# Chunks of x behind the fifth weight slot, roots ahead of requests, the output tail in another order, and the first feed-forward block made chunk by chunk

## The chip, the cores and the metric

The kernel runs on all 8 NeuronCores of one Trainium2 chip (two dies of four cores), one program, without exchange between the cores. Times are device microseconds of the slowest core. Each core has TensorE (PE), VectorE (DVE), ScalarE (ACT), GpSimd (POOL) and SyncE (SP), and 16 DMA engines that all queues share.

## What is computed

One layer of a diffusion backbone, for 8192 prompt tokens and 4096 latent tokens of width 1024. Each core gets 1536 tokens (12 chunks of 128). Cut to its steps:

```python
def _layer(x, mod, ...):                       # mod: 9 rows of w_ada, from silu(c)
    hh = _rms(x, g_norm[0]) * (1 + mo(1)) + mo(0)
    x = x + 0.5 * mo(2) * _rms(_swiglu(hh, w_ffn1_in, w_ffn1_out), g_norm[1])
    hh = _rms(x, g_norm[2]) * (1 + mo(4)) + mo(3)
    y, Sf, Sb = _mixer(hh, ...)                # w_in; retention in both directions; spatial
    x = x + mo(5) * _rms(y, g_norm[3])         # gating; gates; w_out
    hh = _rms(x, g_norm[4]) * (1 + mo(7)) + mo(6)
    x = x + 0.5 * mo(8) * _rms(_swiglu(hh, w_ffn2_in, w_ffn2_out), g_norm[5])
```

`_swiglu(h, w1, w2)` is `(silu(a) * b) @ w2` with a and b the halves of `h @ w1`; D_FF is 2816, 22 blocks of 128. The mixer's retention carries a state over chunks of 128 tokens, once forwards and once backwards: o = (q k^T * decay) v + q S, S = decay S + k^T v.

## The kernel before

**Order.** One function, `order(on)`, names every step in one sequence; each engine's program walks through it and does its own part of the steps that it knows. So each engine's queue is in that order, and engines meet at semaphores: `m.up` names what an instruction finishes, `m.need` gives the waits for names. The steps that matter here:

- `sq(L, c)`: ScalarE squares and sums a chunk of x; POOL makes the root from it (two small operations, lines 1245 and 1248: the "root"). `pre(L, c)`: VectorE makes the normed, modulated rows `xn` in two operations (lines 1013, 1019; `xn` has two buffers). `T(L, c)`: TensorE transposes them (line 598), ScalarE evicts them to `hT` (line 813).
- `hid(L, j, t)`: hidden block j for token tile t of 512: 8 matmuls into bank a, 8 into bank b, silu of a on ScalarE (line 834), product with b on VectorE (line 1052).
- `y(L, c)` and `y3`: the output matmuls of a feed-forward; `post(L, c)`: square of the output on ScalarE (827), root on POOL, two operations on VectorE (1038 reads the banks, 1041 adds to x), store of x by SyncE.
- `K(G, c)`: k (8 matmuls) and v (16) of a chunk; k through VectorE (lines 1059 to 1084), v through ScalarE (840). `UB(c)`: the backward state of a chunk: four matmuls, a scaled copy on ScalarE (856), the state on VectorE (1093). `q`, `kq`, `uf`, `sc`, `g`, `o`, `vs`, ... are the steps of the forward loop over the chunks of a group G; in group 1 (chunks 8 to 11) early hidden blocks `hid(2, ...)` of the second feed-forward fill it, in banks 2 and 3.
- `ada0` makes modulation rows 1 and 0 with full width (four slices each; VectorE adds them into `RA` and `RB`), `ada(r)` the rows for the other context; its VectorE part adds biases and SyncE stores the row.

**Stages.** Start: setup, ada0, chunks 0 to 3 normed and transposed, then `hid(0, 0, 0)` needs all four. First feed-forward to about 430 us with its tail (`y3`) running into `K` and `UB` of chunks 7 to 0; forward loop of group 0; spatial gating and gates; output `W(0, c)`; `K`/`UB` of chunks 11 to 8; the loop of group 1; second feed-forward.

**Weights.** They come in slices of 128 x 2048 in the order in which TensorE first uses them, through 12 slots, requested by POOL (line 1237, `weights()`), the first 12 at once and each further one when TensorE has freed its slot. `weights()` runs after every step of POOL's walk: it asks for the slot's release once the walk has come to the step that frees it, and POOL waits there. Roots of later steps are behind that wait and behind the requests. The first twelve slices are four of ada 1, four of ada 0 and `("w1", 0, 0)` to `("w1", 0, 3)`. Behind k and v of group 0 (slices 69 to 74) come q, g, vs, u.

**x.** Chunks of x for the first norm go to `xst` by SyncE: chunk 0 at once, 1 to 3 when the slice `("ada", 1, 3)`, the fourth, has landed, 4 to 7 when `("ada", 0, 0)`, the fifth, has.

**Banks.** PSUM has 8 banks; `Ring` hands them out in turn (`take`, `take2` for pairs, `give` for a fixed place) together with the names that must have been read before. `toks2` makes 1024 columns in a pair of banks and waits for both before its first matmul.

Of the kernel before, what the change touches and what calls it, by code (L numbers as in the profile page):

```python
# [15 lines left out]
NSLOT = 12  # L16
# [130 lines left out]
def order(on):  # L147
# [6 lines left out]
    for c in range(4):  # L154
        on("pre", 0, c + 1)
        on("T", 0, c)
        if c < 2:
            on("ada", c)
        on("sq", 0, c + 4)
    for i, (j, t) in enumerate([(j, 0) for j in range(4)] + [(j, t) for j in range(8) for t in range(2) if j > 3 or t]):  # L160
        if i < 3:
            on("pre", 0, i + 5)
        elif 11 <= i < 15:
            on("pre", 0, i - 3)
        on("hid", 0, j, t)
        if i < 4:
            on("T", 0, i + 4)
        elif 12 <= i:
            on("T", 0, i - 4)
        if 7 <= i < 11:  # L170
            on("sq", 0, i + 1)
        if i == 11:
            on("ada", 2)
    for j in range(8):
        on("hid", 0, j, 2)
    for j in range(8, NJ):
        for t in range(3):
# [26 lines left out]
    on("post", 0, 11)  # L204
    on("sq", 1, 9)
    on("pre", 1, 9)
    on("T", 1, 8)
    on("K", 0, 6)
    on("UB", 7)
    on("sq", 1, 10)  # L210
    on("pre", 1, 10)
    on("T", 1, 9)
    on("K", 0, 5)
    on("UB", 6)
    on("sq", 1, 11)
    on("pre", 1, 11)
    on("T", 1, 10)
    on("K", 0, 4)
    on("UB", 5)
    on("T", 1, 11)  # L220
    for c in range(3, -1, -1):
        on("K", 0, c)
        on("UB", c + 1)
    on("UB", 0)
    for G in range(2):
        first, last = chunks(G)[0], chunks(G)[-1]
# [57 lines left out]
        if G == 0:  # L284
            for c in range(8):
                on("W", 0, c)
                if c >= 2:
                    on("sq", 2, c - 2)
                    on("pre", 2, c - 2)
                on("post", 1, c)  # L290
                if c >= 3:
                    on("T", 2, c - 3)
                if c in (2, 6):
                    on("K", 1, 11 if c == 2 else 10)
            on("sq", 2, 6)
# [12 lines left out]
            on("hid", 2, 1, 0)  # L308
            on("UB", 8)
# [23 lines left out]
def build_program():  # L333
# [21 lines left out]
    with es:  # L355
# [136 lines left out]
        def S_out(n):  # L492

            return xb[:, 0, :] if n < 2 else SS[(n // 2) % 2][:]

# [3 lines left out]
        def S_free(n):  # L499

            return [("st_s", n - 3)] if n % 2 == 0 and n > 4 else [("xn", 1, 11)] if n in (2, 4) else []

        m = Marks()
# [5 lines left out]
        def pe_prog(pe):  # L509
# [32 lines left out]
            def toks2(group, wname, cidx, last, *frees, at=None):  # L542
                b, before = banks.take2(group, *frees) if at is None else banks.give(at, 2, group, *frees)
                for half in range(2):
                    toks(group, b + half, before, wname + (half,), cidx, last, half == 1)

# [43 lines left out]
            def T(L, cidx):  # L590
# [162 lines left out]

            steps = {"setup": setup, "ada0": ada0, "ada": ada, "T": T, "hid": hid, "y": y, "y3": y3, "K": K, "UB": UB, "q": q, "g": g, "kq": kq, "uf": uf, "sc": sc, "o": o, "rgT": rgT, "vs": vs, "u": u, "sp": sp, "gates": gates, "W": Wo}

# [9 lines left out]
        def act_prog(a):  # L765
# [76 lines left out]
            def store(n):  # L842
# [3 lines left out]
                for w in m.need("act", done):  # L846
                    a.wait_ge(*w)
                a.dma_start(out=st_out[cidx // 4, (cidx % 4) // 2, d], in_=S_out(n)).then_inc(*m.up(f"st_s{(n // 2) % 2 if n > 1 else 2}", ("st_s", n), step=16))

# [43 lines left out]
            def vs(G, cidx):  # L893
                first, last = chunks(G)[0], chunks(G)[-1]
                if cidx == (first + 1 if G else last):
                    store(n_f(last))
                free = [("vn", cidx - 2)] if cidx - 2 >= first else [("rg", last - 1 + cidx % 2)] if G else [("st_x", 9), ("xn", 1, 9)] if cidx else [("st_s", 1), ("Sb", 5), ("Sbbf", 5)]
                for w in m.need("act", ("vs_ps", cidx), *free):
# [20 lines left out]
        def dve_prog(v):  # L919
# [71 lines left out]

            def ada(r):
                i = r // 3
# [219 lines left out]

            steps = {"setup": setup, "ada0": ada0, "ada": ada, "pre": pre, "post": post, "hid": hid, "K": K, "UB": UB, "q": q, "qa": qa, "qd": qd, "uf": uf, "sc": sc, "o": o, "rg": rg_, "vst": vst, "vn": vn, "sp": sp, "gates": gates}
            order(lambda name, *a: steps[name](*a) if name in steps else None)


        def pool_prog(g):
# [76 lines left out]
        def sp_prog(s):  # L1295
# [3 lines left out]
            def setup():  # L1299
# [35 lines left out]
            def ada(r):  # L1335
                for w in m.need("sp", ("adar", r)):
# [235 lines left out]
```

## Time and profile before

| | us |
|---|---|
| timed runs | 1291.24, 1383.99 (median 1337.61) |
| the profiled execution | 1289.25 |
| its span, slowest core (cores: 1281.1 to 1287.7) | 1287.7 |
| TensorE busy (matmul) | 1213.7 (94%) |
| VectorE, ScalarE, GpSimd busy | 563.9, 378.8, 221.8 |
| TensorE waits for weight slices | 15.5 in 5 |
| TensorE waits for `xn` | 14.4 in 8 |
| mean granted TensorE clock, of full | 0.974 |

The span runs from the first to the last instruction; the execution's time has some 1.5 us more around it. A matmul of 512 columns takes about 0.22 us of TensorE's queue at full clock and 0.43 at half. What counts is where TensorE waits, and where it runs at half clock. The median beside the profile holds one execution that took 1383.99.

### The profile page before, as it was taken

Reading aid. Unit: us, or ns where it says so; the run is one execution under the profiler, and the core shown is the slowest. Engines: PE = TensorE matmul, PEld = TensorE weight load, DVE = VectorE, ACT = ScalarE, POOL = GpSimd, SP = SyncE. Lnnn points to the kernel's source line nnn. Section 1 sums busy time; section 2 is a strip of 40 time slices with the busy share of each in tenths; the row PEclk is TensorE's granted clock in tenths of the full one; section 3 lists DMA queues with packets and bytes.
Section 4 is the critical chain, followed back from the end, with each engine's and each line's share of the span. In section 5 each row is a group of like instructions: output and inputs, shape, how many; then the busy total and the mean of one; then the engine's idle time right before and its main releaser. Section 6 shows DMA issues by size and latency. Waiting matters only on the chain.

```text
span 1287.7 us, 17684 instructions; the slowest of 8 cores (1281.1 to 1287.7 us)
## 1 busy us (share of the span) xinstructions
PE 1213.7 (94%) x6321; PEld 579.6 (45%) x6321; DVE 563.9 (44%) x865; ACT 378.8 (29%) x557; POOL 221.8 (17%) x395
## 2 busy tenths in 40 slices
PE   5499999999999889999999988998999999999997
PEld 2244444444444444554444434554444444444443
DVE  3535122221443786987533485466435221121232
ACT  3333111111222434883211254362123211111111
POOL 2210111110112222342000242322112010000000
PEclk9599999999999998999999999999999999999999
DMA  8991799998237955049343559769976473331332
GB/s 139 224 199 39 119 167 171 167 145 190 99 115 152 202 113 123 17 79 197 67 84 66 117 166 200 127 137 158 162 131 158 80 123 52 55 57 51 115 115 98
DMA packets 44987, 160.17 MB, mean 124 GB/s; under 512 B 5779, under 2 KB 5979, under 8 KB 44894
## 3 DMA queue, kind: packets, MB, share of 16 engines
q0 software_dynamic: 27312, 97.66, 46.7%
q1 hardware_dynamic: 15862, 55.10, 14.3%
q10 hardware_dynamic: 1728, 6.29, 1.3%
q8 instruction: 52, 0.85, 0.3%
q14 instruction: 33, 0.27, 0.1%
HBM read 231.44 MB, written 25.24 MB: 199 GB/s over the span
## 4 chain that ended last, share of the span: by engine, by line
PE 86%; DVE 4%; DMA 3%; ACT 2%; issue 2%; POOL 1%; ACTq 0%; DVEq 0%; POOLq 0%; SPq 0%
PE ps L516 85%; DMA sb_W<-w_all 2%; DMA sb_U<-x_in 2%; PE ps L598 1%; DVE sb_t L1013 1%; DVE sb_Sb L1093 1%; DVE sb_xn L1019 1%; POOL sb_rst L1248 0%; PE ps L672 0%; ACT sb_U L856 0%; ACT sb_Sfbf L870 0%; POOL sb_rst L1245 0%; PE ps L708 0%; DVE sb_t L1038 0%; ACT sb_xn L878 0%
## 5 line engine op out<-in xcount | busy, mean ns | idle before, releaser
L516 PE MATMUL ps<-sb_hT,sb_W 128*128 128x512 bf16 x2688 | 596.3, 381 | 3.8 <-ACT sb_hT L813 3.8
L516 PEld LDWEIGHTS ps<-sb_hT,sb_W 128*128 128x128 bf16 x2688 | 261.7, 98 | 314.2 <-issue 9.8
L516 PE MATMUL ps<-sb_W,sb_U 128*128 128x512 bf16 (+1 forms) x1312 | 287.0, 381 | 16.6 <-DMA sb_W<-w_all 15.5
L1052 DVE TENSOR_TENSOR sb_U<-sb_tmp,ps 128x512 bf16<-128x512 f32 x132 | 90.5, 686 | 317.0 <-PE ps L516 296.3
L516 PEld LDWEIGHTS ps<-sb_W,sb_U 128*128 128x128 bf16 x1312 | 130.3, 100 | 167.1 <-issue 19.2
L1237 POOL DMA_DIRECT2D sb_W<-w_all x186 | 100.7, 550 | 594.3 <-PE ps L516 571.4
L516 PE MATMUL ps<-sb_W,sb_hT 128*128 128x512 bf16 x768 | 179.2, 389 | 14.0 <-DVE sb_Sb L1093 5.2
L834 ACT ACTIVATE sb_tmp<-ps 128x512 f32<-128x512 f32 x132 | 78.8, 597 | 328.6 <-PE ps L516 320.7
L516 PEld LDWEIGHTS ps<-sb_W,sb_hT 128*128 128x128 bf16 x768 | 75.2, 100 | 103.5 <-issue 24.4
L1038 DVE SCALAR_TENSOR_TENSOR sb_t<-ps,sb_rst,sb_RG 128x1024 f32<-128x1024 f32 x35 | 44.9, 1284 | 147.0 <-POOL sb_rst L1248 146.1
L827 ACT ACTIVATE sb_junk<-ps 128x1024 bf16<-128x1024 f32 x35 | 35.8, 1024 | 197.1 <-PE ps L516 197.1
L516 PE MATMUL ps<-sb_U,sb_W 128*128 128x512 bf16 x384 | 86.8, 379 | 0.6 <-DVE sb_W L1180 0.6
L1245 POOL TENSOR_SCALAR sb_rst<-sb_ssq 128x1 f32<-128x1 f32 x72 | 20.2, 280 | 347.3 <-ACT sb_junk L827 208.8
L913 ACT ACTIVATE sb_tmp<-ps 128x512 f32<-128x512 f32 x48 | 28.6, 597 | 126.3 <-PE ps L516 126.0
L516 PEld LDWEIGHTS ps<-sb_U,sb_W 128*128 128x128 bf16 x384 | 37.5, 98 | 46.2 <-issue 1.1
L1248 POOL TENSOR_TENSOR sb_rst<-sb_rst,sb_cols 128x1 f32<-128x1 f32 x72 | 49.5, 688 | 10.7 <-POOL sb_rst L1245 0.2
L813 ACT ACTIVATE sb_hT<-ps 128x1024 bf16<-128x1024 bf16 x36 | 36.7, 1021 | 45.5 <-PE ps L598 45.3
L1204 DVE TENSOR_TENSOR sb_tmp<-sb_tmp,ps 128x512 f32<-128x512 f32 x24 | 16.5, 687 | 67.3 <-PE ps L516 67.3
L1041 DVE TENSOR_TENSOR sb_xb<-sb_xb,sb_t 128x1024 f32<-128x1024 f32 x35 | 42.9, 1225 | 6.4 <-DVE sb_t L1038 6.4
L516 PE MATMUL ps<-sb_U 128*128 128x256 bf16 (+1 forms) x240 | 37.2, 264 | 3.4 <-DVE sb_Sa L1093 1.2
L598 PE MATMUL ps<-sb_identB,sb_xn 128*128 128x128 bf16 x288 | 23.6, 229 | 14.4 <-DVE sb_xn L1019 14.4
L1019 DVE TENSOR_TENSOR sb_xn<-sb_t,sb_RB 128x1024 bf16<-128x1024 f32 x28 | 34.3, 1226 | 4.3 <-DVE sb_t L1013 2.9
(141 smaller groups left out, 755.1 us busy)
## 6 DMA issues: line engine op xcount, KB each, us to landing
sb_W<-w_all POOLq DMA_DIRECT2D x186, 512.0 KB, 11.4
xs<-sb_xb SPq DMA_DIRECT2D x24, 512.0 KB, 2.9
sb_xb<-xs SPq DMA_DIRECT2D x24, 512.0 KB, 4.4
sb_U<-x_in SPq DMA_DIRECT2D x12, 512.0 KB, 22.3
sb_xb<-x_in SPq DMA_DIRECT2D x12, 512.0 KB, 5.5
y_out<-sb_xb SPq DMA_DIRECT2D x11, 512.0 KB, 2.9
sb_RG<-rows_s SPq DMA_DIRECT2D x7, 512.0 KB, 8.2
st_out<-sb_Sb ACTq DMA_DIRECT2D x6, 512.0 KB, 8.5
```

The lines of the kernel that those rows point to most:

```text
L516: ins = pe.matmul(out, lhsT=lhsT, rhs=rhs, start=start, stop=stop)
L598: ins = pe.transpose(out=out[:, k * 128:(k + 1) * 128], in_=src[:, k * 128:(k + 1) * 128], identity=identB[:])
L813: a.activation(out=hT[:, :, cidx * 128:(cidx + 1) * 128], in_=src.rearrange("p (k q) -> p k q", q=128), func=AF.Copy).then_inc(*m.up("act_ ...
L827: a.activation(out=two(junk[:]), in_=pair(b), func=AF.Square, scale=1.0 / 32, accum_out=ssq[:, n:n + 1]).then_inc(*m.up("act_tile", ("post ...
L834: a.activation(out=tmp3[:, i, :], in_=ps[:, banks.at(("a_ps", L, j, t)), :], func=AF.Silu).then_inc(*m.up("act_tile", ("silu", L, j, t)))
L913: a.activation(out=tmp3[:, i, :], in_=ps[:, banks.at((f"g{nm}_ps", e, t)), :], func=AF.Sigmoid).then_inc(*m.up("act_tile", (f"sig_{nm}", e ...
L1019: v.tensor_tensor(out=xn[:, n % 2, :], in0=t1[:], in1=RB_(L, cidx)[:], op=ALU.add).then_inc(*m.up("dve_tile", ("xn", L, cidx)))
L1038: v.scalar_tensor_tensor(out=two(t1[:]), in0=pair(b), scalar=rst[:, n:n + 1], in1=two(RG[:]), op0=ALU.mult, op1=ALU.mult).then_inc(*m.up(" ...
L1041: v.tensor_tensor(out=x, in0=x, in1=t1[:], op=ALU.add).then_inc(*m.up("dve_tile", ("x", L, cidx)))
L1052: v.tensor_tensor(out=hidden[:, j, t * 512:(t + 1) * 512], in0=tmp3[:, i, :], in1=ps[:, banks.at(("b_ps", L, j, t)), :], op=ALU.mult).then ...
L1237: g.dma_start(out=Wt[i % NSLOT][:], in_=w_all[WIDX[key]]).then_inc(*m.up(f"w{i % NSLOT}", ("w", name), step=16))
L1248: g.tensor_tensor(out=col, in0=col, in1=half[:, 0:1], op=ALU.pow).then_inc(*m.up("pool_tile", done))
```

## The change

- SyncE requests chunks 1 to 7 of x all together, when the fifth slice has landed.
- The start's order: `sq(0, 4)` and on stand behind the first block; the new step `first(c)` makes `hid(0, 0, 0)` in four parts of 128 columns, each when its chunk is transposed, and the later `hid(0, 0, 0)` is empty on TensorE. VectorE's and SyncE's part of `ada` is a step of its own, `row`; rows 0 and 1 stand behind `first(3)`.
- POOL asks for a slot three steps after the one that frees it, so roots of those steps go first.
- Tail of the first feed-forward: `sq`/`pre` of chunks 9, 10, 11 and their `T` each stand one `K`/`UB` later. For this the backward states 2 and 3 lie in `xb[:, 1]`, not in the buffer that chunk 11's norm reads.
- Behind the output of group 0, `hid(2, 0, 0)` stands ahead of `T(2, 5)` and `hid(2, 1, 0)` ahead of `T(2, 7)`.
- `toks2` at a fixed place asks for its two banks one by one.

```diff
@@ order
     for c in range(4):
-        on("pre", 0, c + 1)
+        if c < 3:
+            on("pre", 0, c + 1)
         on("T", 0, c)
+        if c:
+            on("first", c - 1)
         if c < 2:
             on("ada", c)
-        on("sq", 0, c + 4)
+    on("first", 3)
+    on("row", 0)
+    on("row", 1)
+    on("sq", 0, 4)
+    on("pre", 0, 4)
     for i, (j, t) in enumerate([(j, 0) for j in range(4)] + [(j, t) for j in range(8) for t in range(2) if j > 3 or t]):
         if i < 3:
+            on("sq", 0, i + 5)
             on("pre", 0, i + 5)
...
     on("post", 0, 11)
-    on("sq", 1, 9)
-    on("pre", 1, 9)
     on("T", 1, 8)
     on("K", 0, 6)
     on("UB", 7)
+    on("sq", 1, 9)
+    on("pre", 1, 9)
+    on("K", 0, 5)
+    on("UB", 6)
+    on("T", 1, 9)
     on("sq", 1, 10)
     on("pre", 1, 10)
-    on("T", 1, 9)
-    on("K", 0, 5)
-    on("UB", 6)
+    on("K", 0, 4)
+    on("UB", 5)
+    on("T", 1, 10)
     on("sq", 1, 11)
     on("pre", 1, 11)
-    on("T", 1, 10)
-    on("K", 0, 4)
-    on("UB", 5)
+    on("K", 0, 3)
+    on("UB", 4)
     on("T", 1, 11)
-    for c in range(3, -1, -1):
+    for c in range(2, -1, -1):
...
             on("pre", 2, 6)
+            on("hid", 2, 0, 0)
             on("T", 2, 5)
...
             on("UB", 10)
+            on("hid", 2, 1, 0)
             on("T", 2, 7)
-            on("hid", 2, 0, 0)
             on("K", 1, 8)
             on("UB", 9)
-            on("hid", 2, 1, 0)
             on("UB", 8)
@@ states
-            return xb[:, 0, :] if n < 2 else SS[(n // 2) % 2][:]
+            return xb[:, n // 2, :] if n < 4 else SS[(n // 2) % 2][:]
@@ TensorE
             def toks2(group, wname, cidx, last, *frees, at=None):
-                b, before = banks.take2(group, *frees) if at is None else banks.give(at, 2, group, *frees)
+                if at is None:
+                    b, before = banks.take2(group, *frees)
+                    free = [before, before]
+                else:
+                    free = [banks.give(at + 1, 1, group, *frees)[1]]
+                    b, before = banks.give(at, 1, group, *frees)
+                    free.insert(0, before)
...
+            def first(cidx):
+                marks = (("a_ps", 0, 0, 0), ("silu", 0, 0, 0)), (("b_ps", 0, 0, 0), ("hid", 0, 0, 0))
+                w = W(("w1", 0, 0))
+                ts = slice(cidx * 128, (cidx + 1) * 128)
+                for i, (group, free) in enumerate(marks):
+                    b, before = banks.take(group, free) if cidx == 0 else (banks.at(group), ())
+                    for k in range(8):
+                        for x in m.need("pe", *before, ("w", ("w1", 0, 0)), ("hT", 0, cidx)):
+                            pe.wait_ge(*x)
+                        mm(ps[:, b, ts], w[:, k * 256 + i * 128:k * 256 + i * 128 + 128], hT[:, k, ts], k == 0, k == 7, *([group] if k == 7 and cidx == 3 else []))
@@ POOL, weights()
-                        if slots.freed[names[i - NSLOT]] > at["stage"]:
+                        if slots.freed[names[i - NSLOT]] > at["stage"] - 3:
                             return
@@ SyncE, setup
-                for w in m.need("sp", ("w", ("ada", 1, 3))):
-                    s.wait_ge(*w)
-                for i in range(1, 4):
-                    load_xst(i)
                 for w in m.need("sp", ("w", ("ada", 0, 0))):
                     s.wait_ge(*w)
-                for i in range(4, 8):
+                for i in range(1, 8):
                     load_xst(i)
```

Left out are the releases that go with the moved states, and the `row` steps of rows 2 to 8, which stand right behind their `ada`.

## Rows read from the trace of the kernel before

**Rows 1.** The page, busy time of each engine.
```profile
PE 1213.7 (94%) x6321; PEld 579.6 (45%) x6321; DVE 563.9 (44%) x865; ACT 378.8 (29%) x557; POOL 221.8 (17%) x395
```

**Rows 2.** TensorE's waits over the span: us in total, times, longest.
```profile
PE ps L516 <- DMA sb_W<-w_all: 15.5, 5, 4.2
...
PE ps L516 <- DVE sb_U L1052: 3.5, 4, 1.2
```

**Rows 3.** Timeline of the start: start us, us, instructions [idle before <-releaser].
```profile
27.37 8.10 SPq L1297 DMA_DIRECT2D sb_U<-x_in  x7
...
27.44 1.87 PE L516 MATMUL ps<-sb_W,sb_U 128*128 128x256 bf16 x8 [3.21 <-DMA sb_W<-w_all]
...
33.50 1.87 PE L516 MATMUL ps<-sb_W,sb_U 128*128 128x256 bf16 x8 [4.19 <-DMA sb_W<-w_all]
...
50.00 1.28 DVE L1013 SCALAR_TENSOR_TENSOR sb_t<-sb_U,sb_rst,sb_RA 128x1024 f32<-128x1024 f32 x1
...
58.78 4.33 POOL L1237 DMA_DIRECT2D sb_W<-w_all  x8 [0.86 <-PE ps L516]
...
61.00 1.23 DVE L1019 TENSOR_TENSOR sb_xn<-sb_t,sb_RB 128x1024 bf16<-128x1024 f32 x1
...
64.64 5.34 PE L516 MATMUL ps<-sb_hT,sb_W 128*128 128x512 bf16 x16 [1.26 <-ACT sb_hT L813]
...
65.90 1.42 POOL L1248 TENSOR_TENSOR sb_rst<-sb_rst,sb_cols 128x1 f32<-128x1 f32 x1
...
68.97 0.56 POOL L1248 TENSOR_TENSOR sb_rst<-sb_rst,sb_cols 128x1 f32<-128x1 f32 x1
...
69.83 0.61 PE L598 MATMUL ps<-sb_identB,sb_xn 128*128 128x128 bf16 x8
```

**Rows 4.** Windows: stretch, its us, busy by engine, PEclk, DMA share, GB/s.
```profile
65.00:70.00 5.00, 5.00 (x20) 2.08 (x19) 2.53 (x3) 2.69 (x4) 2.87 (x5) 0.68 0.99 203
...
437.00:442.00 5.00, 5.00 (x25) 2.31 (x24) 4.58 (x7) 0.60 (x1) 0.00 (x0) 0.68 1.05 238
...
773.00:779.00 6.00, 5.99 (x25) 3.02 (x26) 4.98 (x4) 3.21 (x4) 2.16 (x3) 0.57 0.98 186
...
800.00:806.00 6.00, 5.50 (x26) 2.57 (x27) 0.94 (x2) 0.60 (x1) 0.00 (x0) 1.00 1.04 236
```

**Rows 5.** Timeline of the first feed-forward's tail.
```profile
436.00 5.30 PE L516 MATMUL ps<-sb_W,sb_hT 128*128 128x512 bf16 x16 [2.58 <-DVE sb_t L1038]
...
437.36 1.28 DVE L1013 SCALAR_TENSOR_TENSOR sb_t<-sb_xb,sb_rst,sb_Sb 128x1024 f32<-128x1024 f32 x1
...
443.56 1.66 DVE L1093 SCALAR_TENSOR_TENSOR sb_xb<-sb_xb,sb_cc,ps 128x256 f32<-128x256 f32 x4 [0.54 <-ACT sb_U L856]
...
445.69 1.28 DVE L1013 SCALAR_TENSOR_TENSOR sb_t<-sb_xb,sb_rst,sb_Sb 128x1024 f32<-128x1024 f32 x1 [0.48 <-POOL sb_rst L1248]
...
448.45 0.61 PE L598 MATMUL ps<-sb_identB,sb_xn 128*128 128x128 bf16 x8 [0.65 <-DVE sb_xn L1019]
...
455.60 0.61 PE L598 MATMUL ps<-sb_identB,sb_xn 128*128 128x128 bf16 x8 [0.92 <-DVE sb_xn L1019]
```

**Rows 6.** Line 1237's issues at 399.4, 410.3 and 417.9, from issue to landing.
```profile
DMA to landing us min/median/max: 7.0/7.0/7.0
...
DMA to landing us min/median/max: 13.9/13.9/13.9
...
DMA to landing us min/median/max: 19.5/19.5/19.5
```

**Rows 7.** Timeline behind the output of group 0.
```profile
770.25 1.28 DVE L1013 SCALAR_TENSOR_TENSOR sb_t<-sb_xb,sb_rst,sb_RA 128x1024 f32<-128x1024 f32 x1 [1.81 <-POOL sb_rst L1248]
...
773.01 1.01 PE L598 MATMUL ps<-sb_identB,sb_xn 128*128 128x128 bf16 x8 [4.49 <-DVE sb_xn L1019]
...
793.10 0.60 PE L516 MATMUL ps<-sb_U 128*128 128x256 bf16 x4
...
800.50 1.89 PE L516 MATMUL ps<-sb_W,sb_hT 128*128 128x512 bf16 x8 [2.91 <-DVE sb_Sb L1093]
```

More of the change, by code:

```diff
@@ L173, in order @@
             on("ada", 2)
+            on("row", 2)
     for j in range(8):
@@ L180, in order @@
             on("ada", j // 2 - 1)
+            on("row", j // 2 - 1)
     for c in range(9):
@@ L499, in S_free @@
         def S_free(n):
-            return [("st_s", n - 3)] if n % 2 == 0 and n > 4 else [("xn", 1, 11)] if n in (2, 4) else []
+            return [("st_s", n - 3)] if n % 2 == 0 and n > 6 else [("xn", 1, 11)] if n in (4, 6) else [("st_x", 9), ("xn", 1, 9)] if n == 2 else []
         m = Marks()
@@ L542, in toks2 @@
             def toks2(group, wname, cidx, last, *frees, at=None):
-                b, before = banks.take2(group, *frees) if at is None else banks.give(at, 2, group, *frees)
+                if at is None:
[5 more added lines that the diff above has]
+                    free.insert(0, before)
                 for half in range(2):
-                    toks(group, b + half, before, wname + (half,), cidx, last, half == 1)
+                    toks(group, b + half, free[half], wname + (half,), cidx, last, half == 1)
             def setup():
@@ L752, in Wo @@
                         mm(ps[:, b + half, :], ypre_[G][:, kk, tok(G, cidx)], w[:, o_:o_ + 512], kk == 0, kk == 7, *names)
-            steps = {"setup": setup, "ada0": ada0, "ada": ada, "T": T, "hid": hid, "y": y, "y3": y3, "K": K, "UB": UB, "q": q, "g": g, "kq": kq, "uf": uf, "sc": sc, "o": o, "rgT": rgT, "vs": vs, "u": u, "sp": sp, "gates": gates, "W": Wo}
+            steps = {"setup": setup, "ada0": ada0, "ada": ada, "T": T, "first": first, "hid": hid, "y": y, "y3": y3, "K": K, "UB": UB, "q": q, "g": g, "kq": kq, "uf": uf, "sc": sc, "o": o, "rgT": rgT, "vs": vs, "u": u, "sp": sp, "gates": gates, "W": Wo}
             def on(name, *args):
@@ L847, in store @@
                     a.wait_ge(*w)
-                a.dma_start(out=st_out[cidx // 4, (cidx % 4) // 2, d], in_=S_out(n)).then_inc(*m.up(f"st_s{(n // 2) % 2 if n > 1 else 2}", ("st_s", n), step=16))
+                a.dma_start(out=st_out[cidx // 4, (cidx % 4) // 2, d], in_=S_out(n)).then_inc(*m.up(f"st_s{(n // 2) % 2 if n > 3 else 2 + n // 2}", ("st_s", n), step=16))
             def UB(cidx):
@@ L896, in vs @@
                     store(n_f(last))
-                free = [("vn", cidx - 2)] if cidx - 2 >= first else [("rg", last - 1 + cidx % 2)] if G else [("st_x", 9), ("xn", 1, 9)] if cidx else [("st_s", 1), ("Sb", 5), ("Sbbf", 5)]
+                free = [("vn", cidx - 2)] if cidx - 2 >= first else [("rg", last - 1 + cidx % 2)] if G else [("st_s", 2 * cidx + 1), ("Sb", 5 - 2 * cidx), ("Sbbf", 5 - 2 * cidx)]
                 for w in m.need("act", ("vs_ps", cidx), *free):
@@ L990, in ada0, with row @@
                 t1_by[0] = ("RA", 0, 0)
-            def ada(r):
+            def row(r):
                 i = r // 3
@@ L1212, in gates @@
                     gain(G, e + 2)
-            steps = {"setup": setup, "ada0": ada0, "ada": ada, "pre": pre, "post": post, "hid": hid, "K": K, "UB": UB, "q": q, "qa": qa, "qd": qd, "uf": uf, "sc": sc, "o": o, "rg": rg_, "vst": vst, "vn": vn, "sp": sp, "gates": gates}
+            steps = {"setup": setup, "ada0": ada0, "row": row, "pre": pre, "post": post, "hid": hid, "K": K, "UB": UB, "q": q, "qa": qa, "qd": qd, "uf": uf, "sc": sc, "o": o, "rg": rg_, "vst": vst, "vn": vn, "sp": sp, "gates": gates}
             order(lambda name, *a: steps[name](*a) if name in steps else None)
@@ L1329, in load_x @@
                 src = x_in if L == 0 else xs
-                held = [("rg", 7)] if n == 15 else [("rg", 11)] if n == 23 else [("Sf", 0), ("Sfbf", 0)] if n == 14 else [("st_s", 1), ("Sb", 5), ("Sbbf", 5)] if n == 12 else []
+                held = [("rg", 7)] if n == 15 else [("rg", 11)] if n == 23 else [("Sf", 0), ("Sfbf", 0)] if n == 14 else []
                 for w in m.need("sp", *([("st_x", n - 12)] if L else [("adar", 8)]), *held, *([("st_x", n - 4), ("xn",) + divmod(n + 8, 12)] if n >= 4 else [])):
@@ L1333, in load_x, with rows @@
                 s.dma_start(out=xb[:, n % 4, :], in_=src[cidx * 128:(cidx + 1) * 128, :]).then_inc(*m.up(f"ld_x{n % 4}", ("ld_x", L, cidx), step=16))
-            def ada(r):
+            def rows(r):
                 for w in m.need("sp", ("adar", r)):
@@ L1407, in end @@
                     s.wait_ge(*w)
-            steps = {"setup": setup, "ada": ada, "pre": pre, "post": post, "K": K, "vn": vn, "y": y, "end": end}
+            steps = {"setup": setup, "row": rows, "pre": pre, "post": post, "K": K, "vn": vn, "y": y, "end": end}
             order(lambda name, *a: steps[name](*a) if name in steps else None)
```

2 lines of the change are left out of this document (added).

## Prediction

> **What bounds the kernel.** I read the page first: TensorE is busy 1213.7 of the span's 1287.7 us, so only some 74 us are to be had [rows 1]. Its list of waits says what the gaps hang on, the largest being weight slices with 15.5 us; the product of a hidden block has 3.5 [rows 2]. Then the timeline around each gap that an edit touches: the start [rows 3], the tail of the first feed-forward [rows 5], the output of the first mixer group with what follows it [rows 7]. A third cost lies behind the gaps: after a gap the clock is at its half level for a while. In the windows, 65 to 70 us has 0.68, 437 to 442 has 0.68, 773 to 779 has 0.57 [rows 4]: 64%, 64% and 86% of them at half. Work done at half costs half its time again, so these are some 1.6, 1.6 and 2.6 us. The gaps before them were 1.26 (the last of several), 2.58 and 4.49 us; the 2.91 us before 800.50 left the clock at 1.00 [rows 3 to 5, 7].
>
> The profiled execution took 1289.25 us for a span of 1287.7. The two timed ones are 1291.24 and 1383.99, median 1337.61; the sum is made against 1289.25 and forecasts an execution like it.
>
> **Part 1, the start.** Before, chunks 1 to 3 of x are requested at 27.37, as soon as the fourth weight slice is there (used at 27.44); the fifth, beside them and the rest of chunk 0, is used at 33.50, 6.1 us on [rows 3]. Now it runs without chunks 1 to 3. I take 3.6 us for it (estimate: bytes in equal shares, three fifths of the 6.1), and the three slices behind it keep their company of chunks, so the eighth comes 2.5 us earlier too; bounds 0 and 4. VectorE's first `xn` step then starts at 47.5 in place of 50.00. Four such steps of 2.72 us (1.28 and 1.23 with gaps) follow without the two row steps between, so the fourth `xn` is there at 58.2; before, it started its last operation at 61.00 and ended at 62.23. That is 4.0 us.
>
> `first` puts the first hidden block into gaps of TensorE: 64 matmuls of 128 columns, under 0.08 us each at full clock (the eight of that width at 69.83 took 0.61), in place of 16 of 512 that took 5.34 us at mostly half clock [rows 3]. But what is late next is the transposition of chunk 4. It came at 69.83, right behind those 5.34 us; its `xn` had long been ready. Now its square stands behind the eviction of chunk 3 on ScalarE (done at 60.6: `xn` 58.2, `first(1)` and a transposition until 59.6, eviction 1.0), takes 1.25, meets POOL which issues eight weight requests in 4.33 us right behind the ada block (before at 58.78, now about 57.8 to 62.5), so the root (1.0) is at 63.5, the `xn` at 66.1, the transposition at 66.2: 3.6 us earlier, with TensorE idle for 4.7 us before it. After such a gap I charge the 2.6 us of the window at 773. Sum -3.6 + 2.6 = -1.0; bounds -3.6 (clock stays up) and +0.5 (root and requests collide fully). The rows of ada 0 and 1 stand after `first` now; the four late chunks of x are requested behind them within a microsecond of 61 as before, and are not needed until 96.
>
> A rule speaks against this part. POOL's second operation of a root took 1.42 us at 65.90 beside VectorE, 0.56 at 68.97 [rows 3]. The Trainium skill, SBUF — State Buffer, section "SBUF: two separate sides", says that VectorE and GpSimd share one port pair which is locked for a whole instruction. By it the root of chunk 4 may stand behind a two-input VectorE operation, and the transposition would come 0.9 us later; by the row's short value it doesn't. I keep the short one, VectorE being idle there.
>
> **Part 2, roots ahead of requests.** POOL may wait for a freed slot only three steps later. In the hidden loops no POOL step lies between, so nothing moves. Where steps lie between, requests come later. The second slice of k and the first three of v were requested from 399.4 on (first landing 7.0 us later); now behind the root of chunk 7, at 410.3. The last slice of v was requested at 410.3 and took 13.9 [rows 6]; now behind the root of chunk 8, at 421.1. TensorE wants the last at 430.2. At the pace of before, (424.2 - 406.4)/4 = 4.45 us a slice, five requested from 410.3 on end at 417.3 + 17.8 = 435; with the queue empty ahead of them and less beside them I take 431 (estimate). That is +0.8, bounds 0 and +5; the whole delay passes on, as the square of chunk 11 stands behind v on ScalarE. The six requests after the last k/v block of the second group move from 789.5 to about 798.8; g uses them from 816.6, a margin of 18 us for three slices: 0, at worst +3. The gain: the root of chunk 5 in the mixer's output stood behind four requests, and VectorE waited 1.81 us for it before 770.25 [rows 7]. It enters part 4.
>
> **Part 3, the tail of the first feed-forward.** The first wait, 2.58 us at 436.00, hangs on chunk 11's read of the output banks, behind the same v block on ScalarE; it stays, with its half clock. Before, VectorE did chunk 9's `xn` at 437.36, while nothing else was due. Now that stands behind UB 7, whose state step at 443.56 is bound by ScalarE; VectorE is idle for 3 us there, and the `xn` starts at 445.69, where chunk 10's did. From then on VectorE is full (2.6 for an `xn`, 2.9 for k, 1.65 for a state) and TensorE needs 5.9 per round. The transpositions of chunks 9 and 10 come where those of 10 and 11 came (448.45, 455.60 [rows 5]), and chunk 11 needs a third place: TensorE is there at 461.8, its `xn` at 455.55 + 2.9 + 1.65 + 2.6 = 462.7. The waits are 1.1, 0.9 and 0.9 in place of 0.65 and 0.92: +1.4. Bounds -1.6 (waits 0.65 and 0.92 vanish) and +3. The state buffers moved to `xb` free nothing that TensorE waits for.
>
> **Part 4, hidden blocks ahead of transpositions.** The 4.49 us gap before 773.01 is filled: `hid(2,0,0)` is 16 matmuls, 3.45 us at full clock, and chunk 5's `xn` is ready at 771.1 since VectorE starts at 768.45, not at 770.25 [rows 7]. TensorE goes on without the half clock and is through k/v block 9 at 777.9 (771.8, a transposition and UB 11 of 0.45 each, 5.2). But VectorE is the slower one there: output step 7 to 773.8, `xn` 6 from 774.2, the new product 0.7, `xn` 7, then state 11 at about 782.0. UB 10 wants the bank pair that state 11 frees, so TensorE waits 3.9 us at 778.1. Then `hid(2,1,0)` 3.45, a transposition 0.45, k/v block 8 in 5.2: end 791.8 in place of 793.1 [rows 7], -1.3. I charge 2.6 for the clock after the 3.9 us wait: +1.3. From the end of block 8 to the first q it was 7.4 us (793.1 to 800.50): eviction, scale, state, scale, state, in series. This chain is as long now, but `hid(2,1,0)` has left it, so TensorE waits 6.5 in place of 2.9 and restarts at half clock: +2.6. Sum +3.9; bounds -1.3 and +6.
>
> The row at 800.50 and the rows at 436.00 and 773.01 differ on when a wait costs the clock. The Trainium skill, TensorE: Matmul & The Clock Gate, section "HAM oscillation — how this bites in real kernels", says that long idle gaps between bursts make each burst start throttled. By it all three new gaps (4.7, 3.9, 6.5) are charged; by the 2.91 us row alone none is, and the total would be 7.8 us lower. The gaps are nearer to 4.49, so I charge them.
>
> **Part 5, banks asked for one by one.** g's first half needs the bank freed by the silu, only the second the one freed by the product. Four waits of 3.5 us in all [rows 2] lie before g; half a g is 1.8 us, longer than the longest (1.2). So -3.5; bounds -3.5 and -1.
>
> **Sum.** -1.0 + 0.8 + 1.4 + 3.9 - 3.5 = +1.6: 1290.9, say 1291. All low bounds: -3.6 + 0 - 1.6 - 1.3 - 3.5 = -10.0, 1279. All high bounds: 0.5 + 5 + 3 + 3 + 6 - 1 = +16.5; two thirds of it, as they are independent: 1300.
>
> **Rivals.**
> A, the forecast, waits move and the half clock eats the gains: 1291, own range 1286 to 1296. Chance 0.50.
> B, the clock stays at full after the new gaps: 1291.0 - 7.8 = 1283. For it: the row at 800.50. Against: the other two. 0.30.
> C, slower: late slices. If slices keep the pace of 4.45 us, the last of v lands at 435, not 431: 1291 + 4 = 1295, and with g's three at their bound 1298. It decides from where the last of v lands after 432; 26 us, over 2%, would need it 25 us later than that. For it: 19.5 us from request to landing at 417.9 [rows 6]. Against: that was a queue of slices, which the later requests don't find. 0.14.
> D, nothing changes at all, each gap reappears elsewhere at its old size: 1289. 0.06.
>
> A measurement of this kernel tells about 2% (26 us) from no change; no case reaches that: same 0.96, faster 0.02, slower 0.02. Range 1280 to 1300, which cuts about 0.1 on each side.
>
> **What would show it.** Right: fourth `xn` near 58, transposition of chunk 4 near 66 after a gap above 4 us; transpositions 9, 10, 11 each with a wait; no gap before chunk 5's of the third stage, but 4 us at UB 10 and 6 us before q 8; no `L1052` waits before g. Wrong: full clock in the windows after these gaps, a DMA wait at the k/v block 7, or a UB 10 without wait.

## The result, and the profile after

| | before | changed |
|---|---|---|
| median of the timed runs, us | 1291.06 | 1298.50 |
| ratio changed to before (95% interval) | | 1.0062 (1.0051 to 1.0072) |
| profiled execution, us | 1289.25 | 1298.3 |
| its span on the slowest core, us | 1287.7 | 1296.7 |

The changed kernel is 0.6% slower, 8 us; the forecast was +1.6 and 1291. The median of before shown ahead of the prediction held an execution in the chip's slower state; with ten runs it is 1291.06. Below, a ratio of 1.001 counts as 1.3 us.

The view of the cores, changed kernel (us from first to last instruction):

```profile
core 0: 1283.9 us, clock 0.980
...
core 3: 1295.4 us, clock 0.973
...
core 6: 1288.1 us, clock 0.976
core 7: 1296.7 us, clock 0.972
```

In this execution core 0, on which all rows ahead of the prediction were read, gained 3.8 us. Core 7 lost 10.9 (1285.8 before), core 1 lost 13.4, core 3 8.1. In before the eight lay within 6.6 us of each other, now within 12.8, and the time is that of the slowest. Which core that is changes: in eleven executions of the changed kernel core 0 took between 1283.9 and 1297.7 us and was the slowest in three of them, and seven of the eight were the slowest at least once. So it is the distance between the cores that grew, not a property of core 7. TensorE's busy row is [rows 1] again, plus the 48 small matmuls that `first` has more:

```profile
PE 1217.4 (94%) x6369; PEld 581.5 (45%) x6369; DVE 564.2 (44%) x865; ACT 378.5 (29%) x557; POOL 222.8 (17%) x395
```

TensorE's waits on core 7 (us in total, times, longest), to be held against [rows 2]. The four waits before g are gone (one product, 0.3, is left elsewhere). New are the conversion of a k (L1113), and longer state waits (L1125):

```profile
PE ps L528 <- DMA sb_W<-w_all: 16.5, 6, 3.9
PE ps L616 <- DVE sb_xn L1051: 12.3, 7, 3.9
...
PE ps L528 <- DVE sb_Sb L1125: 7.5, 2, 5.4
PE ps L528 <- DVE sb_Sa L1125: 4.0, 2, 3.6
...
PE ps L528 <- DVE sb_U L1113: 3.4, 1, 3.4
PE ps L528 <- ACT sb_xb L932: 3.0, 2, 2.1
```

**Where the time goes.** Core 7's timeline of TensorE at the first k/v block. Cores 1, 2, 3, 4 and 7 wait there for the last slice of v, 3.0 to 4.1 us each; cores 0, 5 and 6 have no DMA wait at all:

```profile
428.52 1.02 PE L528 MATMUL ps<-sb_W,sb_hT 128*128 128x512 bf16 x4 [0.67 <-DMA sb_W<-w_all]
433.45 1.87 PE L528 MATMUL ps<-sb_W,sb_hT 128*128 128x512 bf16 x4 [3.90 <-DMA sb_W<-w_all]
...
440.06 3.61 PE L528 MATMUL ps<-sb_W,sb_hT 128*128 128x512 bf16 x16 [0.50 <-DVE sb_t L1070]
...
450.83 0.61 PE L616 MATMUL ps<-sb_identB,sb_xn 128*128 128x128 bf16 x8 [1.10 <-DVE sb_xn L1051]
...
457.98 0.61 PE L616 MATMUL ps<-sb_identB,sb_xn 128*128 128x128 bf16 x8 [0.93 <-DVE sb_xn L1051]
...
465.12 0.61 PE L616 MATMUL ps<-sb_identB,sb_xn 128*128 128x128 bf16 x8 [0.92 <-DVE sb_xn L1051]
```

The last slice of v was asked for at 419.4 on core 7 and took 13.9 us, so it landed at 433.3; on core 0 at 416.7, and took 8.5:

```profile
419.39 2.22 POOL L1269 DMA_DIRECT2D sb_W<-w_all  x4
```

In the group loop two requests now stand between POOL's product (line 1314) and the root of o (line 1292). Before, they were issued at 552.99, where nothing waited. POOL and then TensorE of core 7, where the wait was 1.2 before:

```profile
562.16 1.18 POOL L1269 DMA_DIRECT2D sb_W<-w_all  x2
563.34 1.05 POOL L1292 TENSOR_TENSOR sb_rn<-sb_rn,sb_cols 128x4 f32<-128x4 f32 x1
```
```profile
571.64 0.60 PE L528 MATMUL ps<-sb_U 128*128 128x256 bf16 x4 [2.13 <-ACT sb_xb L932]
572.07 0.62 PE L740 MATMUL ps<-sb_identB,sb_U 128*128 128x128 bf16 x8
572.52 5.30 PE L528 MATMUL ps<-sb_W,sb_hT 128*128 128x512 bf16 x16
```

Sixteen matmuls take 5.30 us behind that wait, 3.62 at full clock. In the output of the first mixer group, the requests of two slices now come at 736.92, shortly ahead of a load of x asked for at 740.29; before, they came at 720.71 and 724.16, and the slices had landed before the load. VectorE and TensorE, core 7:

```profile
751.69 1.25 DVE L1073 TENSOR_TENSOR sb_xb<-sb_xb,sb_t 128x1024 f32<-128x1024 f32 x1 [4.13 <-DMA sb_xb<-xs]
752.86 0.68 DVE L1113 CAST sb_U<-ps 128x512 bf16<-128x512 f32 x1
```
```profile
753.68 4.52 PE L528 MATMUL ps<-sb_W,sb_U 128*128 128x512 bf16 x13 [3.36 <-DVE sb_U L1113]
```

That load took 11.3 us; the one at the same place before, asked for at 732.7, took 4.2. The first line is of the changed kernel, the second of before (line 1361 and 1333 on core 7):

```profile
DMA to landing us min/median/max: 11.3/11.3/11.3
```
```profile
DMA to landing us min/median/max: 4.2/4.2/4.2
```

VectorE waits for that load on all eight cores, 1.6 to 4.6 us, and on none in before. And behind it, part 4, answering to [rows 7]:

```profile
781.62 0.61 PE L616 MATMUL ps<-sb_identB,sb_xn 128*128 128x128 bf16 x8
...
792.69 1.01 PE L528 MATMUL ps<-sb_U 128*128 128x256 bf16 x4 [3.64 <-DVE sb_Sa L1125]
793.50 5.76 PE L528 MATMUL ps<-sb_hT,sb_W 128*128 128x512 bf16 x16
...
806.15 0.60 PE L528 MATMUL ps<-sb_U 128*128 128x256 bf16 x4 [0.83 <-ACT sb_U L872]
812.12 3.24 PE L528 MATMUL ps<-sb_W,sb_hT 128*128 128x512 bf16 x8 [5.37 <-DVE sb_Sb L1125]
```

By the end of the start the cores lie up to 6 us apart (the fourth `xn` ends between 55.2 and 61.0 us in the changed kernel), so stretches between milestones are the fairer measure. Each goes from the start of one instruction to the start of another. Means over the eight cores of each profiled execution, us (the columns behind the second are kernels of the next section):

| stretch | before | changed | e1 | e8 | f1 | c1 | f3 |
|---|---|---|---|---|---|---|---|
| VectorE's read of the output of chunk 9 to first v eviction | 6.66 | 9.69 | 6.66 | 6.66 | 6.66 | 6.66 | 6.66 |
| last forward state of group 0 to first sigmoid | 48.29 | 49.98 | 48.30 | 49.56 | 49.77 | 48.29 | 48.29 |
| last sigmoid to v eviction of block 8 | 71.17 | 75.40 | 72.89 | 75.14 | 72.85 | 71.30 | 69.01 |
| from there to the first q copy of group 1 | 9.23 | 10.57 | 10.60 | 10.66 | 10.70 | 9.60 | 10.12 |
| from there to its first sigmoid | 93.40 | 89.53 | 89.66 | 90.04 | 89.04 | 90.10 | 89.45 |

### The profile page after: what moved, and what is told of

It is laid out like the page before. It is cut to its first block, busy times and chain, and to the rows that moved or that the text cites. A ratio compares the mean times of both kernels' runs of the same rounds, so it can differ in the third digit from the quotient of the medians.

```text
span 1296.7 us, 17763 instructions; the slowest of 8 cores (1283.9 to 1296.7 us)
## 1 busy us (share of the span) xinstructions
PE 1217.4 (94%) x6369; PEld 581.5 (45%) x6369; DVE 564.2 (44%) x865; ACT 378.5 (29%) x557; POOL 222.8 (17%) x395
## 4 chain that ended last, share of the span: by engine, by line
PE 84%; DMA 5%; DVE 5%; issue 2%; ACT 2%; POOL 2%; ACTq 0%; DVEq 0%; POOLq 0%; SPq 0%
PE ps L528 82%; DMA sb_W<-w_all 4%; DVE sb_t L1045 1%; PE ps L616 1%; DMA sb_xb<-xs 1%; DVE sb_xn L1051 1%; ACT sb_U L888 1%; POOL sb_W L1269 0%; DVE sb_Sb L1125 0%; POOL sb_rst L1280 0%; DVE sb_t L1070 0%; PE ps L704 0%; PE ps L740 0%; ACT sb_junk L836 0%; DVE sb_xb L1073 0%
## 5 line engine op out<-in xcount | busy, mean ns | idle before, releaser
L528 PE MATMUL ps<-sb_hT,sb_W 128*128 128x512 bf16 (+1 forms) x2736 | 599.4, 378 | 2.9 <-ACT sb_hT L845 2.9
L528 PEld LDWEIGHTS ps<-sb_hT,sb_W 128*128 128x128 bf16 x2736 | 264.5, 98 | 313.7 <-issue 12.1
L1280 POOL TENSOR_TENSOR sb_rst<-sb_rst,sb_cols 128x1 f32<-128x1 f32 x72 | 49.1, 682 | 10.8 <-POOL sb_rst L1277 0.4
```

What stands on the lines that cost most here:

```text
L528: ins = pe.matmul(out, lhsT=lhsT, rhs=rhs, start=start, stop=stop)
L1280: g.tensor_tensor(out=col, in0=col, in1=half[:, 0:1], op=ALU.pow).then_inc(*m.up("pool_tile", done))
```

## The experiments

Two theories. **L**: the requests that come three steps later are the loss, in the three places above. **W**: the new waits of the tail and of part 4, with their half clock, are. Four of the kernels (f1 to f4) had been run once before, which gave traces, to which their expectations refer, but no time that can be compared.

| kernel | us (before beside it) | ratio to before | 95% |
|---|---|---|---|
| e1: changed, requests at once | 1289.5 (1290.3) | 0.9989 | 0.9979 to 0.9999 |
| e2: before, requests late | 1302.4 (1290.3) | 1.0084 | 1.0069 to 1.0098 |
| e3: changed, hidden blocks back | 1296.8 (1290.3) | 1.0046 | 1.0034 to 1.0058 |
| e4: before, new start | 1288.7 (1290.3) | 0.9989 | 0.9980 to 0.9997 |
| e5: e1, old tail | 1287.1 (1289.1) | 0.9983 | 0.9973 to 0.9993 |
| e6: before, banks one by one | 1285.8 (1289.1) | 0.9974 | 0.9962 to 0.9985 |
| e8: changed, 16 requests at once | 1293.5 (1289.1) | 1.0028 | 1.0017 to 1.0040 |
| c1: before, start and banks | 1285.1 (1289.1) | 0.9967 | 0.9955 to 0.9979 |
| f1: e8, two more at once | 1291.1 (1290.8) | 1.0002 | 0.9993 to 1.0010 |
| f2: c1, four requests late | 1286.7 (1290.8) | 0.9966 | 0.9953 to 0.9978 |
| f3: c1, one hidden block ahead | 1284.5 (1290.8) | 0.9949 | 0.9937 to 0.9961 |
| f4: before, chunks of x alone | 1292.1 (1290.8) | 1.0009 | 1.0000 to 1.0018 |

A difference between two of these ratios is good to some 0.0017, 2 us. The kernel before took 1289.1 to 1290.8 us beside the different groups, and the expectations in us were written for 1290.3. So they are held against the ratio times 1290.3, not against the us of the table.

**e1, requests at once.**

```diff
-                        if slots.freed[names[i - NSLOT]] > at["stage"] - 3:
+                        if slots.freed[names[i - NSLOT]] > at["stage"]:
```

> The changed kernel, but POOL waits for a freed slot at the step that frees it, as before. Theory L (late slices): on core 7 the profile of the changed kernel shows three places where a transfer or a root came late: the last slices of v (waits of 0.67 and 3.90 us before 428.52 and 433.45), two requests put ahead of the root of o (a wait of 2.13 in place of 1.23, then half clock) and the load of x behind two late slices in the output of the first mixer group (VectorE 4.13, TensorE 3.36). From milestones that is 5.4 + 1.7 + 3.0 = 10.1 us on core 7. By L this kernel takes 1288.5 to 1291 us, 8 to 10 below the changed one, and none of the three waits is left; the root of chunk 5 in the output stands behind four requests again. Rival W (the new waits of the tail and of UB 10 and q 8, with their half clock, are the cost): this kernel takes 1296 to 1299 us. In between, 1292 to 1296, both hold a part.

L held, W fell as the main cause. 9.4 us of the changed kernel hang on this one line, and what is left of the change is slightly faster than before (0.1%, which its interval hardly tells from none). TensorE's gap at the group loop, core 3, is back at its old size:

```profile
568.92 0.60 PE L528 MATMUL ps<-sb_U 128*128 128x256 bf16 x4 [1.23 <-ACT sb_xb L932]
```

**e2, the same line alone in the kernel before** (the diff is e1's, read backwards).

> The kernel before, and of the change only the requests that come three steps later. Theory L: slower by 6 to 9 us, 1297 to 1300, with a wait for a slice at k/v block 7 on the slower cores and one for a load of x in the output of the first mixer group; core 0 loses least. Rival W: 1290 to 1292, as the forecast gave this part +0.8 us and a gain of up to 1.8 for the root of chunk 5.

Slower by 10.8 us, more than L's 6 to 9 and 1.4 more than the same line cost in the changed kernel, which is within the 2 us. Its slowest core, 6, shows the same wait:

```profile
436.52 1.86 PE L516 MATMUL ps<-sb_W,sb_hT 128*128 128x512 bf16 x4 [4.47 <-DMA sb_W<-w_all]
```

What I had called the gain of this part is here too, on core 0, and it is none: the wait before chunk 5 falls from 4.49 to 2.60, and the one at UB 10 rises from 1.23 to 3.41, since UB 10 hangs on VectorE's state 11:

```profile
773.14 0.84 PE L598 MATMUL ps<-sb_identB,sb_xn 128*128 128x128 bf16 x8 [2.60 <-DVE sb_xn L1019]
...
784.90 1.01 PE L516 MATMUL ps<-sb_U 128*128 128x256 bf16 x4 [3.41 <-DVE sb_Sa L1093]
```

**e8 and f1, the places one after another.**

```diff
-                        if slots.freed[names[i - NSLOT]] > at["stage"] - 3:
+                        if slots.freed[names[i - NSLOT]] > at["stage"] - (0 if 66 <= i < 82 else 3):
```

These are 16 requests (the expectations say 17 and, with f1's two, 19). f1 has `66 <= i < 82 or i in (115, 116)` there, the last two being the slices in front of the load of x.

> The changed kernel, with the 17 requests around the first k/v blocks (the second slice of k, v, q, g and the first of the gate) at the step that frees their slot, all others three steps later. It tells the three places apart. If the late slices of v cost what the milestones show (5.4 us on core 7, 0 on core 0), and the slowest of eight cores is always one that waits, it takes 1293 to 1295 us: 4 to 5 less than the changed kernel, with 4 to 5 left over for the root of o and the load of x. If v alone is the cost: 1289 to 1290. If the cores that wait there win it back later: 1297 to 1298.

> The changed kernel with 19 requests at the step that frees their slot: the 17 around the first k/v blocks and the two of the first mixer group's output. With the 17 alone the ratio to before was 1.0028. The stretch from the last sigmoid of the first group to the first v eviction of block 8, in the mean of cores 0 to 3, is 75.4 us with the 17 and 73.4 with the 19, and no wait for a load of x is left. By that this kernel has a ratio of 1.0010 to 1.0020 (1.3 to 2.6 us slower than before). If other cores don't follow: 1.0028.

e8: 1.0062 falls to 1.0028, so these 16 requests cost 4.4 us. That it is the slices of v is read from the trace: none of the eight cores waits for a slice at the first k/v block any more, and the first row of the stretches is back at 6.66. f1: down to 1.0002, another 3.4 us, more than expected; the stretch to block 8 falls by 2.3 in the mean (75.14 in e8, 72.85), and no core waits for a load of x there. e1 to f1 leaves 1.7 us, less than the times can tell. In the table of stretches they differ most in the row of the group loop (48.30 and 49.77), where f1 keeps, on core 3:

```profile
568.07 0.60 PE L528 MATMUL ps<-sb_U 128*128 128x256 bf16 x4 [2.12 <-ACT sb_xb L932]
```

So 4.4, 3.4 and 1.7 make up the 9.4 us (each rounded). The first two are told by times and traces. The third is what is left over: the 1.5 us of that row speak for it, and no run put those two requests back alone.

**f2, only the root of chunk 5 ahead of its four requests.**

```diff
-                        if slots.freed[names[i - NSLOT]] > at["stage"]:
+                        if slots.freed[names[i - NSLOT]] > at["stage"] - (3 if 117 <= i < 121 else 0):
```

> Start and banks, and of the later requests only the four behind the last output step of the first mixer group. Without them the ratio is 0.9967. The forecast counted 1.8 us of gain for VectorE. On cores 0 to 3 the same stretch, last sigmoid to v block 8, is 71.3 us without and 72.1 with them: the wait before chunk 5 falls from 4.49 to 2.60, the one before UB 10 rises from 1.51 to 3.53 to 3.66. Theory S (the wait only moves): 0.9965 to 0.9980. Rival (a gain): 0.9945 to 0.9958.

0.9966 against c1's 0.9967: nothing gained, nothing lost that can be measured. The rival asked for 1.2 to 2.8 us less, of which the times alone leave the lower part open; the traces speak against it, since the stretch to block 8 is 1.0 us longer than in c1 (72.28 against 71.30). Ahead of this kernel's first run I had expected 0.998 to 0.999, as "the wait only moves, and is paid in clock twice", and that was a miss too. Core 3 (core 6, the slowest, has the same two waits):

```profile
768.80 0.74 PE L614 MATMUL ps<-sb_identB,sb_xn 128*128 128x128 bf16 x8 [2.59 <-DVE sb_xn L1049]
...
780.56 1.01 PE L526 MATMUL ps<-sb_U 128*128 128x256 bf16 x4 [3.42 <-DVE sb_Sa L1123]
```

**e3, hidden blocks back; e5, old tail; c1, start and banks.** e3 moves the two lines of `hid(2, 0, 0)` and `hid(2, 1, 0)` back, e5 takes the order of before for chunks 9 to 11, both as in the change's diff; c1 is the kernel before with the start and `toks2` of the change.

> The changed kernel with the two hidden blocks of the third stage back in their old places. The forecast of this part was +3.9 us; core 7 shows +3.2 at the end of k/v block 8 and +1.35 at the first q. Theory L: 1294 to 1296 us, 3 to 4.5 less than the changed kernel, and still slower than before. Rival W: 1291 to 1293. If the hidden blocks are worth nothing either way: 1298 to 1299.

> The kernel of the run before last with requests at once (1289.5 us), and the tail of the first feed-forward in its old order too. The forecast charged the new order with +1.4 us. In the profile of the run with requests at once the three transpositions wait 1.10, 0.92 and 0.92 us as forecast, but from the first v eviction to the last state step of that stage it is 52.0 to 53.7 us there and 51.0 to 52.2 before. Theory L (the tail is a small cost, near the forecast): 1288 to 1289.5 us. Rival W (the new waits are a cost of their own, with half clock): 1286 to 1287.5. If the new order were worth something: 1290 or more.

> The kernel before with the start of the change (measured alone 1.6 us faster) and the banks asked for one by one, and neither later requests, nor the new tail, nor hidden blocks ahead. If the two parts add up: 1290.3 - 1.6 - 3.9 = 1284.8 us, so 1284 to 1286, faster than both kernels. If they don't: 1287 to 1289.

e3 gained 2.1 us on the changed kernel, below the 3 to 4.5 of L. e5 gained 0.8 on e1, below what can be told; its ratio makes 1288.1 us against 1290.3, in the range of L. c1 differs from e5 in part 4 (and in the buffers of the first states), and is 2.1 us faster: twice the same figure, each of the size of the error. c1's ratio makes 1286.0, the upper end of the range for parts that add up. It beats both kernels.

**e4, e6, f4, the parts alone.** f4's edit:

```diff
-                for w in m.need("sp", ("w", ("ada", 1, 3))):
-                    s.wait_ge(*w)
-                for i in range(1, 4):
-                    load_xst(i)
                 for w in m.need("sp", ("w", ("ada", 0, 0))):
                     s.wait_ge(*w)
-                for i in range(4, 8):
+                for i in range(1, 8):
```

> The kernel before with the start of the change alone: chunks of x behind the fifth slice, first hidden block chunk by chunk, rows later. The forecast of this part was -1.0 us; the milestones of the changed kernel at the end of the hidden loops show -4.4 on core 0 and -2.0 on core 7. Theory L (the start is worth what the milestones show and everything lost is lost later): 1287 to 1289.5 us. Rival: the start is worth the forecast or nothing, 1290 to 1291.5.

> The kernel before with banks of a pair asked for one by one, and nothing else of the change. The forecast was -3.5 us, four waits of 3.5 us in all before g. In the profile of the changed kernel the stretch from the first q copy of the second group to its first sigmoid is 3.9 us shorter. Expected: 1286 to 1287 us and no wait of the product with the silu before g. Rival: the waits reappear within the same loop, 1289 to 1290.

> The kernel before with chunks 1 to 3 of x requested behind the fifth slice, and nothing else. The start as a whole had a ratio of 0.9989. If the earlier fifth slice brings it: 0.9980 to 0.9995. If the chunk-by-chunk block and the rows behind it bring it: 0.9995 to 1.001. The means of eight cores at the end of the hidden loops differ by up to 2 us from run to run, so the time decides.

The start is worth 1.4 us, in the range of L, and the banks 3.4, as expected: the waits of the first half of g for the product are gone from e6's trace. The chunks of x alone give no gain, but a loss of 1.2 us (interval 0 to 2.3), so what the start brings comes with the block chunk by chunk and the later rows and squares. The trace shows a reason: chunks 4 to 6 now land behind 1 to 3, at 58.1, 62.2 and 64.8 us on core 4, and in the old order ScalarE's squares of them stand ahead of the evictions of chunks 1 to 3. The first hidden block starts at 67.50 there, 7.08 us after TensorE was free. ScalarE, the square of chunk 5 and the evictions behind it:

```profile
62.62 1.06 ACT L804 ACTIVATE sb_junk<-sb_U 128x1024 bf16<-128x1024 f32 x1 [2.34 <-DMA sb_U<-x_in]
63.58 0.19 ACT L804 ACTIVATION_READ_ACCUMULATOR sb_junk<-sb_U 128x1 f32 x1
63.67 1.00 ACT L813 ACTIVATE sb_hT<-ps 128x1024 bf16<-128x1024 bf16 x1
...
65.97 1.00 ACT L813 ACTIVATE sb_hT<-ps 128x1024 bf16<-128x1024 bf16 x1
```

**f3, one hidden block ahead, not two.**

```diff
+            on("hid", 2, 0, 0)
             on("T", 2, 5)
...
             on("T", 2, 7)
-            on("hid", 2, 0, 0)
             on("K", 1, 8)
             on("UB", 9)
             on("hid", 2, 1, 0)
             on("UB", 8)
```

> Start and banks, and only the first hidden block of the last stage ahead of the transposition of chunk 5. On cores 0 to 3 the stretch from the last output step to v block 8 is 18.2 us in place of 20.4, that from there to the first q copy 10.25 in place of 9.67; UB 10 waits 3.24 and q 8 2.91. With both blocks ahead these stretches were 22.0 and 10.7. If this holds on all cores: 1.6 us faster than start and banks alone, ratio 0.995 to 0.996, about 1283.5 us. If the wait at UB 10 is the cost: 0.9967 or more.

0.9949, 6.6 us faster than before and 2.3 than c1, the fastest kernel of all. UB 10's wait is as long as in part 4 (3.24 on core 1 of e5, with both blocks ahead), yet it pays, since the 4.49 in front shrinks to 1.04. What cost was `hid(2, 1, 0)`, taken out of the chain before q 8: e5, which has it ahead too, takes 4.4 us more (0.9983), waits 5.37 before q 8 in place of 2.91, and needs 72.88 and 10.68 us in the third and fourth stretch where f3 needs 69.01 and 10.12. The slowest core, 4:

```profile
769.40 0.61 PE L614 MATMUL ps<-sb_identB,sb_xn 128*128 128x128 bf16 x8 [1.04 <-DVE sb_xn L1049]
...
779.81 0.60 PE L526 MATMUL ps<-sb_U 128*128 128x256 bf16 x4 [3.24 <-DVE sb_Sa L1123]
...
795.11 1.01 PE L526 MATMUL ps<-sb_W,sb_hT 128*128 128x512 bf16 x2 [2.91 <-DVE sb_Sb L1123]
```

## Why the prediction was wrong

| part | forecast, us | measured, us | from |
|---|---|---|---|
| 1, start | -1.0 | -1.4 | e4 |
| 2, later requests | +0.8 | +9.4 | changed less e1 |
| 3, tail | +1.4 | +0.8 | e1 less e5 |
| 4, hidden blocks | +3.9 | +2.1 | e5 less c1 |
| 5, banks | -3.5 | -3.4 | e6 |
| sum | +1.6 | +7.5 (as a whole +8.0) | |

**The step that failed is part 2**, "That is +0.8, bounds 0 and +5": it measured +9.4, above its bound. That the forecast said slower at all is no merit of this step, as its plus came from parts 3 and 4. Three things in it:

- The last slice of v. I let the pace rise above the 4.45 us a slice of before and had it land at 431. Core 7 kept the pace: five slices landed from 415.7 to 433.3, 4.40 us apart. This is rival C's mechanism, "decides from where the last of v lands after 432"; 4.4 us by e8. And the margin was read on one core. In the changed kernel the same slice took 13.9 us on core 7 and 8.5 on core 0, where no wait arose. What makes the difference between the cores was not tried; the slowest sets the time.
- The list of what moves. I wrote "In the hidden loops no POOL step lies between, so nothing moves" and then priced k, v and the six requests before g. Two more places had POOL steps between: the requests in front of the root of o (1.7 us, what is left over) and the two slices in front of loads of x (3.4 us). The second is no late slice at all: the slices were in time, and a transfer of another queue came late beside them.
- The gain. The root of chunk 5 ahead of its four requests was handed to part 4 as "VectorE starts at 768.45". VectorE does start earlier (in e2 the wait before the transposition falls from 4.49 to 2.60), but the wait moves to UB 10 (e2, f2).

**Part 1** came out near its sum with both terms off. "I take 3.6 us for it (estimate: bytes in equal shares ...)" was wrong: the mean distance between the landings of the fourth and the fifth slice is 5.1 us before and 5.2 in the changed kernel, though the chunks no longer lie between (the 6.1 us of the forecast was core 0's own). The fourth `xn` is 1.5 us earlier (59.3 to 57.8 in the mean), not 4.0, and part of that is chance: e6, with the old start, has 58.1. Yet the transposition of chunk 4 is 3.5 us earlier (68.3 to 64.8; forecast 3.6), since what stood in front of it was the hidden block at half clock, now done piece by piece. Core 7, with the wait near the forecast (4.7 was 3.88), and half clock behind it (first line of the windows below):

```profile
65.66 1.01 PE L616 MATMUL ps<-sb_identB,sb_xn 128*128 128x128 bf16 x8 [3.88 <-DVE sb_xn L1051]
```

The root of chunk 4 took 0.22 and 0.56 us with VectorE idle, as I chose. The next, beside VectorE's `xn`, took 1.18 and 1.58. That is in line with the lock of the port pair that VectorE and GpSimd share (the Trainium skill, SBUF — State Buffer, "SBUF: two separate sides").

**Part 3**: the three waits are 1.10, 0.93 and 0.92 where 1.1, 0.9 and 0.9 were forecast.

**Part 4**: mechanism as forecast. No gap before chunk 5's transposition, UB 10 waits 3.64 (3.9), the chain before q 8 0.83 + 5.37 = 6.2 (6.5). The mis-sized term is the 2.6 us of half clock charged twice. Behind UB 10's wait the four small matmuls took 1.01 us in place of 0.60 and the 16 after them 5.76 in place of 3.62, together 2.6 as charged; behind q 8's the eight took 3.24 in place of 1.89, only 1.4 more. The stretches say the same: from c1 to e1 it is +1.6 us to block 8, where +1.3 was forecast, and +1.0 from there to the first q copy, where +2.6 was. So the second charge is the one that was too high, by 1.2 to 1.6 of the 1.8 us between +3.9 and +2.1; the rest is within the error.

**Rival B**, the clock stays up after the new gaps, is out. PEclk of core 7 right behind the waits of 3.88, 2.13, 3.64 and 5.37 us (stretch, its us, busy by engine, PEclk, DMA share, GB/s):

```profile
65.70:69.70 4.00, 4.00 (x16) 1.94 (x17) 3.11 (x3) 2.06 (x3) 0.73 (x3) 0.50 1.02 193
...
572.00:576.00 4.00, 4.00 (x20) 1.78 (x18) 2.45 (x6) 3.13 (x5) 2.95 (x4) 0.57 0.00 0
793.00:797.00 4.00, 4.00 (x13) 1.52 (x12) 2.44 (x6) 0.78 (x1) 0.00 (x0) 0.50 1.03 126
812.00:816.00 4.00, 3.88 (x12) 1.53 (x13) 0.54 (x1) 0.00 (x0) 0.24 (x1) 0.64 1.03 143
```

All show the half level (1.2 GHz) for most or all of the stretch. The other seven cores agree for the last two: behind UB 10's wait of 3.6 us the first 15 or 16 large matmuls took 4.7 to 5.6 us in place of 3.62, and behind q 8's eight took 3.2 to 3.6 in place of 1.89 where all eight were recorded. The rule cited from the Trainium skill (TensorE: Matmul & The Clock Gate, "HAM oscillation — how this bites in real kernels"), that bursts behind idle gaps start throttled, agrees for the three gaps it was weighed for.

**Part 5** came out at -3.4 where -3.5 was forecast; that they agree to 0.1 is chance, as e6's interval goes from -4.9 to -1.9. **The range**, 1280 to 1300, holds 1298.5, as its upper end took in late slices; the predicted size and the chance of 0.14 for them did not.

## What to carry to other kernels

A rule that delays every request of a walk has to be priced at every request: list each with what stands in the steps between, and what else is in flight where it lands. A late request costs even if its own data is in time, when it is in flight beside a transfer that somebody waits for. And where all cores run the same program, read the margin on several cores and executions, since a margin of a few us is there on one and gone on another, and the cores change places. Before an idle stretch is filled, ask which later wait hangs on another engine: filling one gap paid (f3), taking the second block out of the chain that it had covered did not.

## What was not expected of the hardware

- A load of 512 KB by SyncE's queue took 11.3 us with two weight slices of POOL's queue in flight, 4.2 without (8.7 to 11.7 and 4.0 to 6.0 over the eight cores). But three chunks of x asked for between the fourth and the fifth slice did not hold up the fifth: 5.1 us with them, 5.2 without, in the mean of eight cores (3.8 to 6.6 on single ones). Why the one transfer suffers and the other doesn't was not tried.
- A wait of 2.13 us was followed by half clock (5.30 us for 16 matmuls), one of 1.23 at the same place was not. Two longer waits went either way. The 2.91 us ahead of q 8 was followed by full clock on core 0 of before (1.00 in [rows 4]) and by 2.63 us for eight matmuls, in place of 1.89, on core 7 of c1. The 2.58 us at the tail was followed by 5.30 us for 16 matmuls on core 0 of before ([rows 5]) and by 3.61 on its core 7, and by 3.61 on core 0 of the changed kernel. So the prediction's "it stays, with its half clock" could not be read from one core either.
